# Loading two double blocks of up weights in the last projection group of a transformer block instead of in its output stage

## What was changed

The two h buffers, the x tiles, a scratch tile and the pooling weights change places in the lowest 32 KB of the arena, and the places of up blocks 4 and 5 become the odd h buffer (not used by the fifth group) and x tiles 1 and 2. GpSimd issues blocks 4 and 5 at the start of the fifth projection group, once the fourth group's projections are done and all tiles are normalised. The output stage issues blocks 6, 7 and 8 after its tiles 2, 5 and 8, where it issued 4 to 8 after tiles 2, 4, 6, 8 and 10.

```diff
--- before.py
+++ after.py
@@ -468,10 +468,10 @@
         modrow = [af32(132.25 + 4 * i, [1024]) for i in range(6)]
         brow = [af32(156.25 + 4 * i, [1024]) for i in range(6)]
         psF = bank(6, 64)
-        hTg = [abf(0, [8, 640]), abf(10, [8, 512])]
-        xt = [af32(18 + 4 * i, [1024]) for i in range(3)]
-        sq = abf(30, [512])
-        wpool = abf(31, [4, 128])
+        hTg = [abf(8, [8, 640]), abf(0, [8, 512])]
+        xt = [af32(20 + 4 * i, [1024]) for i in range(3)]
+        sq = abf(18, [512])
+        wpool = abf(19, [4, 128])
         win = abf(32, [8, 2048])
         vaug = abf(64, [NV, 4, 192])
         mixT = abf(95.5, [4, 128])
@@ -492,13 +492,13 @@
         hcat = abf(204.875, [4, 2])
         hal = af32(204.9375, [8, 2])
         wout = abf(150.75, [8, 1024])
-        g1row = af32(0, [1024])
-        x1 = [af32(o, [1024]) for o in (166.75, 170.75, 4, 130.25, 134.25)]
+        g1row = af32(8, [1024])
+        x1 = [af32(o, [1024]) for o in (166.75, 170.75, 12, 130.25, 134.25)]
         otmp = [af32(175.75 + 4 * i, [1024]) for i in range(2)]
         xn2 = [abf(183.75 + 2 * i, [1024]) for i in range(4)]
         g2row = af32(200.75, [1024])
         h2T = abf(64, [8, 2050])
-        wup2 = [abf(o, [8, 512]) for o in (32, 40, 48, 56, 8, 16, 24, 142.25, 192.75, 0, 166.75)]
+        wup2 = [abf(o, [8, 512]) for o in (32, 40, 48, 56, 0, 24, 16, 142.25, 192.75, 8, 166.75)]
         wdn_u = [abf(97 + 2 * j, [1024]) for j in range(NJ)]
         G = abf(150.75, [GSLOTS, 256])
         cg = [af32(162.75 + i, [256]) for i in range(3)]
@@ -1394,7 +1394,13 @@
                 for i in range(4):
                     ins = pool.memset(qz[i], 0.0)
                 ins.then_inc(g_qz, 1)
-                for sl in slots:
+                for si, sl in enumerate(slots):
+                    if si == base[4]:
+                        pool.wait_ge(p_qk, len(QK[0]) * part + last_of_group(QK[part], 3))
+                        pool.wait_ge(p_uv, len(UV[0]) * part + last_of_group(UV[part], 3))
+                        pool.wait_ge(g_xn, n0 + NT[part])
+                        load_up(4)
+                        load_up(5)
                     if sl.norm is not None:
                         normalise(sl.norm)
                 q0, u0, m0 = len(QK[0]) * part, len(UV[0]) * part, 20 * part
@@ -1414,8 +1420,8 @@
                     pool.wait_ge(l_x1[n % 5], 16 * (x1_use[part][n % 5] + n // 5 + 1))
                     pool.tensor_tensor(out=x1[n % 5][0:M, :], in0=x1[n % 5][0:M, :], in1=otmp[n % 2][0:M, :],
                                        op=ALU.add).then_inc(g_x1, 1)
-                    if n in (2, 4, 6, 8, 10):
-                        load_up(3 + n // 2)
+                    if n in (2, 5, 8):
+                        load_up(6 + n // 3)
                 pool.wait_ge(stage, 4 * (3 + 3 * part))
 
                 def load_down(j):
```

## The program it belongs to

```python
h = rmsnorm(x, norm1_g) * (1 + sc1) + sh1
q, k, v, u = jnp.split(jnp.einsum('btd,de->bte', h, w_in), ...)
a = neighborhood_attention(rmsnorm(q), rmsnorm(k), v, rpb)    # 8 x 16 window, bias per head
p = multiscale_pool(u, w_pool, pool_scale)
x = x + g1 * jnp.einsum('bte,ed->btd', jnp.concatenate([a, p], axis=-1), w_out)

h = rmsnorm(x, norm2_g) * (1 + sc2) + sh2
up = dwconv3(jnp.einsum('btd,df->btf', h, w_up), conv_w, conv_b)
gate, val = jnp.split(up, 2, axis=-1)
y = jnp.einsum('btf,fd->btd', jax.nn.silu(gate) * val, w_down)
return x + g2 * y
```

## Where the time went without the edit

| what | value |
|---|---|
| time, median of 3 (lowest to highest) | 1925.49 us (1921.23 to 1927.16) |
| span of the profiled execution, slowest core | 1909.8 us |
| spans of the 8 cores | 1892.7 to 1909.8 us |
| mean granted TensorE clock of the dies | 0.930 and 0.929 |
| busy share PE / DVE / ACT / POOL | 85% / 62% / 51% / 34% |
| first and last full addition (L1415) in the output stage, part 0 | starts at 420.44 and 497.65 us |
| the same, part 1 | starts at 1334.48 and 1410.93 us |

### One profiled run, no edit

How to read it: one execution, slowest core, us unless ns; L and a number is a source line. 1 busy time by engine, 2 the same in 40 slices (tenths; PEclk the granted TensorE clock), 3 DMA queues, 4 the chain that set the end, 5 groups by cost and what they waited for, 6 DMA issues and landing times.

```text
span 1909.8 us, 37795 instructions; the slowest of 8 cores (1892.7 to 1909.8 us)
## 1 busy us (share of the span) xinstructions
PE 1628.7 (85%) x11452; PEld 1052.9 (55%) x11452; DVE 1178.6 (62%) x2548; ACT 975.0 (51%) x2058; POOL 645.6 (34%) x678
## 2 busy tenths in 40 slices
PE   3429988878599999999975898887859999999998
PEld 1115555434467777777743455543436777777774
DVE  0015786745467777777743578774547777777774
ACT  0016777655444444444424578764645444444442
POOL 3244210216353333333335321020635333333333
PEclk9759999969799999999996899995979999999999
DMA  9982222499991011011164223349999101101011
GB/s 125 156 205 78 100 91 94 122 214 252 223 157 46 30 39 45 23 45 42 33 160 152 67 99 110 98 117 213 241 222 166 45 24 46 45 24 45 34 35 45
DMA packets 100189, 196.16 MB, mean 103 GB/s; under 512 B 8838, under 2 KB 54022, under 8 KB 99736
## 3 DMA queue, kind: packets, MB, share of 16 engines
q0 software_dynamic: 64672, 60.04, 23.1%
q1 hardware_dynamic: 35320, 133.71, 20.9%
HBM read 220.18 MB, written 33.57 MB: 133 GB/s over the span
## 4 chain that ended last, share of the span: by engine, by line
PE 60%; DMA 15%; DVE 9%; issue 7%; ACT 6%; POOL 3%; SPq 1%; DVEq 0%; ACTq 0%; POOLq 0%
PE ps L899 27%; PE ps L915 14%; DMA x<-s_arena 7%; PE ps L689 4%; PE ps L673 4%; DMA s_arena<-w_ada 2%; DMA s_arena<-w_down 2%; DVE s_arena L1341 2%; PE ps L760 2%; ACT s_arena L985 2%; DVE ps L1208 2%; PE ps L744 1%; PE ps L632 1%; DVE s_arena L1321 1%; DVE s_arena L1145 1%
## 5 line engine op out<-in xcount | busy, mean ns | idle before, releaser
L899 PE MATMUL ps<-s_arena 128*128 128x258 bf16 x5632 | 681.5, 274 | 8.6 <-SPq L617 4.0
L899 PEld LDWEIGHTS ps<-s_arena 128*128 128x128 bf16 x5632 | 548.9, 98 | 156.9 <-issue 14.5
L1437 POOL TENSOR_TENSOR s_arena<-s_arena 128x256 bf16<-128x256 f32 x352 | 256.9, 730 | 599.1 <-ACT s_arena L1101 569.3
L1321 DVE SCALAR_TENSOR_TENSOR s_arena<-ps,s_convw,s_arena 128x256 f32<-128x256 f32 x704 | 336.9, 479 | 189.2 <-ACT s_arena L1089 186.4
L1089 ACT ACTIVATE s_arena<-ps,s_convb,s_convw 128x256 f32<-128x256 f32 x352 | 198.6, 564 | 472.7 <-PE ps L899 472.5
L1324 DVE SCALAR_TENSOR_TENSOR s_arena<-ps,s_convw,s_arena 128x256 f32<-128x256 f32 x704 | 340.4, 483 | 75.6 <-DVE s_arena L1321 2.8
L915 PE MATMUL ps<-s_arena 128*128 128x512 bf16 x1408 | 367.9, 382 | 19.8 <-DVE s_arena L1341 8.5
L915 PEld LDWEIGHTS ps<-s_arena 128*128 128x128 bf16 x1408 | 134.2, 98 | 136.3 <-issue 47.4
L1093 ACT ACTIVATE s_arena<-ps,s_convb,s_convw 128x256 f32<-128x256 f32 x352 | 196.0, 557 | 4.6 <-POOL s_arena L1437 4.4
L1376 POOL TENSOR_SCALAR s_arena<-s_arena,s_stat 128x1024 bf16<-128x1024 f32 x37 | 105.1, 2842 | 212.7 <-ACT s_stat L950 212.7
L985 ACT ACTIVATE s_arena<-ps 128x360 bf16<-128x360 f32 (+3 forms) x256 | 132.2, 527 | 83.0 <-DVE ps L1208 44.8
(11 more groups left out here) (91 smaller groups left out, 1575.3 us busy)
## 6 DMA issues: line engine op xcount, KB each, us to landing
s_arena<-rpbT SPq DMA_DIRECT2D x64, 640.0 KB, 4.6
s_arena<-w_up POOLq DMA_DIRECT2D x44, 512.0 KB, 43.2
s_arena<-xs SPq DMA_DIRECT2D x37, 512.0 KB, 4.2
s_arena<-xp SPq DMA_DIRECT2D x32, 512.0 KB, 8.2
x<-s_arena SPq DMA_DIRECT2D x32, 512.0 KB, 10.5
s_arena<-x SPq DMA_DIRECT2D x32, 512.0 KB, 3.3
s_arena<-w_ada POOLq DMA_DIRECT2D x48, 256.0 KB, 12.2
s_arena<-w_down POOLq DMA_DIRECT2D x44, 256.0 KB, 22.9
```

What stands on the lines that cost most here:

```text
L899: ins = pe.matmul(bank(2 * st_ + which)[:, 0:258], lhsT=wup2[j // 2][:, kc, which * 256 + j % 2 * 128: which * 256 + j % 2 * 128 + 128], r ...
L1321: dve.scalar_tensor_tensor(out=buf, in0=bank(2 * st_ + w)[:, 0:256], scalar=cw[:, ch, 0:1], in1=buf, op0=ALU.mult, op1=ALU.add).then_inc(d ...
L1437: pool.tensor_tensor(out=G[:, k % GSLOTS, :], in0=cv[st_], in1=sg[st_], op=ALU.mult).then_inc(g_G, 1)
```

## A guess before measuring

The prediction took transfers, with up weights a large share, to set the second half of the output stage. It took 12.5 us off per part, 25 us for both: 1925.5 less 25 is 1901 us, range 1891 to 1914.

## On the chip

Run time went down by 0.65%.

| | time, median (lowest to highest) | ratio to the kernel before, 95% interval |
|---|---|---|
| before, 5 executions, the 3 of the first table among them | 1921.23 us (1918.81 to 1927.16) | |
| changed | 1911.59 us (1908.88 to 1940.87) | 0.9935 [0.9919, 0.9951] |
| changed, a second time, with its own runs of before (1915.71 us) | 1904.15 us (1897.50 to 2007.21) | 0.9940 [0.9917, 0.9962] |

The highest times are from executions in which one die was disturbed; the ratios leave those out. The change gives 0.65%, or 12.5 us of 1921 us by the ratio, half of the 25 us forecast. The medians differ by 9.6 us here and by 11.6 us in the second pair. The slowest core's span in the profiled execution is 1908.1 us against 1909.8 us; one execution doesn't show a gain of this size.

The account below looks back on a forecast made before the run.

Parts of the forecast that it names:

- the transfers matter: Output stage, second half: transfers set the pace, ten tiles at 5.72 us each, and up weights are a large share.
- the output stage is as long as the DMA engines' work: Output stage: DMA share 1.13, so moving two blocks out frees 15 us; 12.5 us taken per part.
- priced the two blocks at 17 us of all 16 engines: Software queue: 8.5 us per MB, a block lands as 1 MB, so two blocks are 17 us.
- the moved loads cost nothing in the projection group: Last projection group, DMA share 0.37: moved loads compete with bias tables, no wait expected, at most 1 us.
- The feared case: Last projection group: bias tables held up, four heads late by 5 us each in both parts, 40 us, 1940 us; slower 0.04.
- the up stage starts the same way: Up stage: should start as before, with fewer loads behind it; no gain or loss was given for it.
- the matrix engine's pace allows the gain: Output stage: 15 steps of 3.86 us are 58 us against 76.45 us, leaving 18.5 us to be had.

## Looking back

### Why the forecast had the right sign and twice the size

The change moves two of the nine double blocks of up weights that each part loads ahead of its up stage to the last projection group. The forecast was 1901 us in a range of 1891 to 1914, 25 us less; measured were 1911.6 us, 12.5 us less by the ratio. That the time fell inside the range was in part luck: the forecast put the whole gain into the two output stages, and they gave 5 us of it.

**Main cause of the gain: the transfers matter, as forecast, but at another place.** GpSimd's software queue, which carries the weights, has the same bytes in all but is empty sooner: from 1380 to 1420 us, at the end of part 1's output stage, it moved 1.58 MB against 2.90 MB before, and from 480 to 520 us, around the end of part 0's, 1.53 MB against 3.29 MB. In part 1 the stores at the end of the stage then land sooner (8.8 us against 10.9 on the slowest cores), and in part 0 the down weights behind the blocks do: the first landed 28.8 us into the up stage against 32.8 us before. The last two numbers and the following are means of the 8 cores and of two profiles each, two of the changed kernel and two with the old schedule. Part 1's output stage went from 93.9 to 89.7 us and part 0's up stage from 471.7 to 468.4 us, with a wait for down weights of 4.7 against 6.7 us. Part 0's output stage went from 92.7 to 91.7 us, no more than noise, and the stretch between the parts from 345.8 to 346.4 us. The sum is 8 us of the 12.5 us; what the timed runs gain beyond it the profiles, of one execution each, don't resolve.

**That the output stage is as long as the DMA engines' work: the step that failed.** The forecast priced the two blocks at 17 us of all 16 engines, divided by their share of 1.13, and took 12.5 us off each output stage. Measured are 1.0 and 4.2 us. The engines were shown as full (1.13) and stayed so (1.13) with two blocks fewer issued in the stage, because the stage is paced by something else: SyncE waits for the store of the tile before (n-1) before it loads the next x and goes on, so two stores are in flight and each tile costs half of a store's landing time. While weights were in flight beside it a store took 10.3 us before the change and 10.5 after in the middle of part 0's stage, and the software queue moved 2.48 and 2.47 MB in the same 40 us. Fewer blocks behind in the queue do not make the store at hand faster.

Nor did all of the two blocks' work lie in the stage: weights took 57.3 us of all 16 engines in part 0's output stage before and 52.1 after, 5.2 us less where the forecast had 17, since the last up load issued there had been landing 17.8 us behind the stage's end. In part 1, with 56.6 and 44.0 us, most of it lay inside, and the stage still gave only 4.2 us.

Two runs show that the wait sets the pace, one of each kernel. With SyncE waiting one store further back, so that three may be in flight, the output stages of the kernel before fell from 91.7 and 93.7 to 82.8 and 88.2 us, and those of the changed kernel from 91.7 and 89.7 (mean of its two profiles) to 83.2 and 84.7 us. A third, with no up loads issued in the output stage at all, would alone fit the forecast's view as well: a store landed in 5.2 us in place of 10.5 and additions came every 3.90 us.

That the blocks behind in the queue change nothing is what the Trainium skill leads one to expect (DMA: Bandwidth & Descriptors, section "Queues, rings and completion order"): an engine takes turns, a packet at a time, between the queues that have work for it, so a queue that is never empty takes its turns however long it is. The trace agrees with that, with the equal 2.48 and 2.47 MB.

**That the moved loads cost nothing in the projection group: right.** The forecast allowed 1 us for late bias tables. The DMA share there rose from 0.37 to 0.67. The changed kernel without the two loads, the same matmuls on other weights, took 1902.3 us against 1904.2 us with them on the same chip, within noise. The feared case, heads waiting for tables and 1940 us, did not arise.

**That the up stage starts the same way: missed, by 3 us in the kernel's favour.** The forecast looked at the output stage alone. A part of the blocks that left it had been delaying the down weights: in part 0 their last load landed 17.8 us into the up stage, and that stage queues its own last two up blocks from 9.3 us on, with the down weights behind them. In part 1 it landed at 9.5 us, and that up stage is as long as before. With the store wait relaxed, so that three stores may be in flight, this term is the large one: in the kernel before the up stage of part 0 grew from 472.8 to 482.5 us and its wait for down weights from 7.3 to 16.9 us, while in the changed kernel it stayed at 468.9 us. There the change is worth 15.8 us (1907.7 against 1891.9 us), and bytes do count, but at the next stage's start.

**That the matrix engine's pace allows the gain: right.** The forecast set 3.86 us per tile as the floor; 3.90 us was reached once no up loads were issued in the output stage. The room was there, and the change couldn't reach it.

The new places in the arena, the other part of the diff, have no share in the gain: alone they gave 1916.1 us, ratio 1.0039 to the kernel before.

### What to carry to other kernels

A DMA share near or above 1 doesn't say that the stage is bound by bytes: follow the chain, and if its links are landings that a program waits for one by one, a tile costs a landing divided by the number allowed in flight. Taking bulk loads out from behind such a chain pays only where the bulk queue then runs dry, at the end of the stage or in the next one, so price it there; to speed the chain itself, let one more transfer be in flight (here 0.3% for the old schedule and 1.0% together with the moved loads), and look for the chain that takes over: here it was the loads of x, 13.0 us for three tiles. Price a moved load over all that follows it in its queue, since a stage made shorter can hand its waits to the next.

### What the runs showed of the hardware

A store of 512 KB landed in 5.2 us beside x loads alone and in 10.5 us with weight loads in flight as well, in the same window of the same stage. With three stores allowed in flight in place of two, in the changed kernel, a store did not slow down (8.8 us against 9.7), and the weights gave way: 1.22 MB in those 30 us against 1.71 MB. So what a queue gets of the engines depended on how much was in flight in the other. The two queues' shares added up to between 1.08 and 1.16 in the windows that were full of weights, and the x transfers alone stood at 0.88.
